# Moving one VectorE weight-split step behind the emptying of a PSUM bank in a split-precision projection

**Profiler page.** One profiled execution on the slowest core, in us unless ns is written; L12 is line 12 of the kernel. 1 busy time (PEld: TensorE's weight loads), 2 busy tenths in 40 slices (PEclk: granted clock), 3 DMA queues, 4 the chain that ended last, 5 costly groups with the idle time before them and its releaser, 6 DMA issues. The chain is left out here.

```text
span 1608.7 us, 23934 instructions
## 1 busy us (share of the span) xinstructions
PE 1455.6 (90%) x9314; PEld 808.9 (50%) x9314; DVE 758.8 (47%) x1621; ACT 493.4 (31%) x987; POOL 100.4 (6%) x242
## 2 busy tenths in 40 slices
PE   7999999888799899998779998998999969999996
PEld 4586533222375554322227876787663327756332
DVE  1656432222434635222226655764674337587433
ACT  3222211111215402111125655665312126651211
POOL 0000011100000001110101001000001101000110
PEclk9999999999999999999999999998999999999999
DMA  9985589999862186999997551435187994518796
GB/s 366 372 342 215 230 338 421 420 421 421 367 262 112 53 361 260 421 420 421 421 423 282 199 203 40 157 132 192 38 366 303 420 423 170 233 46 331 327 420 272
DMA packets 62399, 467.31 MB, mean 290 GB/s; under 512 B 7696, under 2 KB 15808, under 8 KB 17472
## 3 DMA queue, kind: packets, MB, share of 16 engines
q1 hardware_dynamic: 62272, 465.59, 71.5%
HBM read 462.81 MB, written 2.76 MB: 289 GB/s over the span
## 5 line engine op out<-in xcount | busy, mean ns | idle before, releaser
L1564 PE MATMUL PS<-ring,catT 128*32 128x512 f32 x3072 | 347.4, 594 | 36.2 <-issue 27.6
L793 PE MATMUL PS<-w_split,h_split 128*128 128x512 f32 x1152 | 271.6, 395 | 6.6 <-DVE w_split L878 6.6
L793 PEld LDWEIGHTS PS<-w_split,h_split 128*128 128x128 f32 x1152 | 214.6, 189 | 57.0 <-DVE w_split L878 8.4
L1564 PEld LDWEIGHTS PS<-ring,catT 128*32 128x32 f32 x3072 | 99.6, 109 | 253.1 <-issue 253.0
L1587 PE MATMUL PS<-ring,hidden_cols 128*32 128x512 f32 x1472 | 167.0, 593 | 32.2 <-issue 26.8
L878 DVE TENSOR_TENSOR w_split<-ring,w_split 128x512 fp32r<-128x512 f32 x192 | 133.3, 709 | 68.1 <-ACT w_split L826 67.6
L826 ACT CAST w_split<-ring 128x512 fp32r<-128x512 f32 x192 | 118.0, 619 | 105.7 <-PE PS L793 105.1
L1713 ACT ACTIVATE hidden_rows<-PS 128x256 f32<-128x256 f32 x48 | 18.4, 384 | 393.4 <-PE PS L1564 393.4
L1587 PEld LDWEIGHTS PS<-ring,hidden_cols 128*32 128x32 f32 x1472 | 50.2, 109 | 143.0 <-issue 143.0
L413 DVE SCALAR_TENSOR_TENSOR ada_part<-ring,silu_c,ada_part 128x768 f32<-128x768 f32 x98 | 99.8, 1019 | 3.4
L484 PE MATMUL PS<-ring,catT 128*128 128x512 f32 x224 | 99.1, 602 | 1.0 <-PEq L986 1.0
(11 more groups left out here) (410 smaller groups left out, 1745.5 us busy)
## 6 DMA issues: line engine op xcount, KB each, us to landing
ring<-in_moe SPq DMA_DIRECT2D x284, 1024.0 KB, 18.5
ring<-in_w_ada SPq DMA_DIRECT2D x16, 3072.0 KB, 12.4
ring<-in_a_w_in SPq DMA_DIRECT2D x23, 2048.0 KB, 12.6
ring<-in_b_w_in SPq DMA_DIRECT2D x8, 2048.0 KB, 22.7
ring<-in_a_w_out SPq DMA_DIRECT2D x2, 3072.0 KB, 11.4
ring<-in_b_w_out SPq DMA_DIRECT2D x2, 3072.0 KB, 9.8
ring<-in_w_mem_kv SPq DMA_DIRECT2D x2, 2048.0 KB, 12.3
first_down<-in_moe SPq DMA_DIRECT2D x4, 1024.0 KB, 11.3
```

What stands on the lines that cost most here:

```text
L793: last = nc.tensor.matmul(PS[:, 2 * (i % 2) + t, :], hs[:, hp, k, t * P:(t + 1) * P], wk[:, (KT * i + k) % splits, wp, :], start=k == 0 an ...
L1564: last = nc.tensor.matmul(PS[lanes, 4 + i % 2, :].rearrange("p (g f) -> p g f", g=2), xf[:, i % 2, k, lanes], gate_up_weights(2 * i + q % ...
```

**Timings so far.**

| | before |
|---|---|
| time, median of 3 runs | 1616.87 us (1610.42 to 1619.67) |
| profiled execution: time | 1610.42 us |
| profiled execution: span | 1608.7 us |
| TensorE (PE) busy | 1455.6 us, 90% |
| VectorE (DVE) busy | 758.8 us, 47% |
| ScalarE (ACT) busy | 493.4 us, 31% |
| mean granted TensorE clock | 0.977 of full speed |

**Task.**

```python
def dilated_mixer(h, w_in, w_out, q_gain, k_gain, rel_bias):
    proj = (h @ w_in).reshape(b, s, A_N_GROUPS, 3, A_HEADS_PER_GROUP, HEAD_DIM)
    for g, (window, dil) in enumerate(A_DILATED):
        q = rmsnorm(proj[:, :, g, 0], q_gain) * ATTN_SCALE
        k = rmsnorm(proj[:, :, g, 1], k_gain)
        v = proj[:, :, g, 2]
...
def forgetting_mixer(h, w_in, f_bias, w_out, q_gain, k_gain):
    proj = h @ w_in
    qkv = proj[..., :3 * B_WIDTH].reshape(b, s, 3, B_HEADS, HEAD_DIM)
    log_f = jax.nn.log_sigmoid((proj[..., 3 * B_WIDTH:] + f_bias).astype(jnp.float32))
    q = rmsnorm(qkv[:, :, 0], q_gain) * ATTN_SCALE
    k = rmsnorm(qkv[:, :, 1], k_gain)
```

**Patch.** In each job's part of the VectorE program, the low part of the sixth chunk of the next job (k = 5) was made ahead of `take`, and those of k = 6 and 7 behind it. Now all three are made behind it, and in one job of the forgetting call behind the first half of the side work too (`side.vector_first`, four operations for the forget gate). The instructions are otherwise the same.

```diff
                             nc.vector.tensor_tensor(zh, zh, stat[:, 3, c].unsqueeze(2).to_broadcast([P, TT * 512 // hd, hd]),
                                                     ALU.mult).then_inc(normed.sem, 1)
-                        low(i + 1, range(splits + 2, splits + 3))
                         if i - 1 in turns:
                             take(turns.index(i - 1))
                         if side is not None and i == 2:
                             side.vector_first(dve)
-                        low(i + 1, range(splits + 3, KT))
+                        low(i + 1, range(splits + 2, KT))
                         low(i + 2, range(0, splits))
                         if side is not None and i == 2:
                             side.vector_last(dve)
```

**After the run.** The kernel now needs 0.53% more time.

The changed kernel takes 1628.2 us (median of 11 runs, 1622.23 to 1633.34) beside 1619.67 us for the kernel before in the same comparison: a ratio of 1.0053, 95% interval 1.0034 to 1.0073. It is slower by about half a per cent, some 8.5 us.

The account below looks back on a forecast made before the run. TensorE was taken to set the pace in the three projection calls. Losses of 3 us in 11 ordinary jobs and 0.7 each in two special ones, 4.4 us, gave 1621 us, 8 times in 10 between 1614 and 1627.

Parts of the forecast that it names:

- a loss of 4.4 us in 13 jobs: Three projection calls: later low parts of chunk 5 cost 3 + 0.7 + 0.7 = 4.4 us, or 0.3%.
- the size of the slack: Dilated job: chunk 5's low part, ready at 905.19, has at most 0.48 us until ScalarE is freed at 905.67.
- the term of 11 ordinary jobs x 0.27 = 3 us: Five jobs per dilated call, one in the forgetting call: the later end overruns the slack by 0.2 to 0.3 us each.
- TensorE sets the pace of these calls: Projection calls: TensorE is busy 212.98 of 225 us around the first two, with no later idle time to return a loss.
- Chunks 6 and 7 catch up: Within a job: a chunk keeps TensorE 1.33 us and its low part takes half of that, so later chunks recover.
- The two special jobs of the forgetting call: Job with the side work reaches chunk 6 0.7 us later; the next, already waiting for chunk 5, takes the whole 0.68.
- Nobody was waiting for the earlier emptied bank: Turned PSUM bank: its next writer is a transposition about a job later, so earlier emptying gains nothing.
- The strongest way to a slower end: All touched jobs: no slack helps, 13 x 0.74 = 9.6 us, 1626.5 us; chance 0.20 of slower by over 0.5%.

**Why the prediction was wrong: the slack ahead of chunk 5.**

The prediction was 1621 us, no change within half a per cent, from a loss of 4.4 us in 13 jobs; the kernel came out at 1628.2 us beside 1619.67, 0.53% slower (0.34 to 0.73%). Of the 7.2 us between 1628.2 and 1621, 2.8 are the starting point (the kernel before took 1616.87 us as a median of 3 runs, 1619.67 as one of 11); the other 4 are the loss, 8.5 us instead of 4.4.

**The main cause.** A job goes through eight weight chunks, 0 to 7, and TensorE needs VectorE's low part of each. In the changed kernel VectorE empties a PSUM bank (0.68 to 0.74 us) ahead of the low part of chunk 5, which TensorE then waits for. From the start of one job's transpositions to the next job's, the ten touched jobs of the two calls for the dilated attention grew from 11.95 to 12.49 us each on average, and the three of the call for the forgetting attention by 0.5, 0.8 and 0.6 us: 7.3 us in all, of 8.5 us measured. With the emptying moved behind chunk 7, and the three low parts still together, the dilated jobs took 11.94 us again and the time was 0.998 of before (0.9957 to 1.0002).

**The step that failed is the size of the slack.** The prediction took chunk 5's low part to have up to 0.48 us to spare in the kernel before: in one dilated job it ended at 905.19, and ScalarE, which waits for TensorE to finish chunk 4, was released at 905.67. But that release isn't when TensorE wants chunk 5. The weight loads of the same job had the answer: TensorE resumed its weight loads at 902.61 and made 30 of them in 6.67 us without a break, so the six of chunk 5 began two chunks later, at 902.61 + 2 x 1.33 = 905.28. The slack was 0.09 us. Three kernels, each traced once, measured it. One small instruction ahead of chunk 5's low part in the order of before, a delay of 0.28 us, cost 0.20 us per job (0.08 free); the change's delay of 0.66 us cost 0.56 (0.10 free); emptying and four small instructions, 1.74 us, cost 1.69 (0.05 free). So the term of 11 ordinary jobs x 0.27 = 3 us was in truth 11 x 0.54 = 5.9 us. (By the prediction's own delay of 0.66 to 0.74 us and slack of 0.48, a job would have lost 0.18 to 0.26 us, a little under the 0.27 that it entered.)

The trace suggests a reason for the 0.39 us between the two readings. Weight loads run ahead of the matmuls: in the changed kernel the loads broke off for 0.68 us while the matmuls beside them show only 0.26 us of idle time. The release, on the other hand, comes after chunk 4's last matmul. The Trainium skill says of the first, on the page "TensorE: Matmul & The Clock Gate" (Step-by-step: what each phase is for), that LDWEIGHTS can be pulled ahead of matmuls in flight while matmuls keep their order; the two gaps, 0.68 and 0.26 us, fit that. Of the second the Trainium skill says, on the page "Perfetto Trace Analysis" (Per-engine timelines), that a matmul's semaphore is pushed once PSUM has acknowledged its writes; the release 0.39 us behind the first load of the next chunk agrees in direction, and no run here splits it into its parts.

**The steps that held.** TensorE sets the pace of these calls and has no later idle time: from the last measured transpositions of the first dilated call to the first of the second it is 91.11 us in the kernel before, 91.07 in the changed one and 91.12 with the largest delay, so no lengthening is given back there (the one further job of the call with the new order, which has no heads, costs nothing), and 17.0 us put into the dilated calls made the kernel 0.88% slower (0.56 to 1.20%; 17.0 us is 1.05%). Chunks 6 and 7 catch up: TensorE's loads of chunks 5 to 7 ran in one piece, 18 in 3.96 us. The two special jobs of the forgetting call (the one with the side work for the forget gate, and the next) were priced well, 0.7 and 0.7 us against 0.8 and 0.6: there TensorE waited for VectorE already, no slack had to be read, and the small delay of 0.28 us came in whole (0.29 in either). For the first, the two times that the prediction took apart give 0.64 rather than 0.7. Nobody was waiting for the earlier emptied bank: with the emptying two low parts later than in the kernel before, the jobs were no longer.

**The strongest way to a slower end** was named as no slack at all with 0.74 us in all 13 jobs, 9.6 us. It came nearer to the measured 8.5 us than the 4.4 forecast. The slack was indeed nearly none, but the delay is the distance from start to start, 0.60 to 0.66 us, and about 0.09 us of it was free in the eleven ordinary jobs; the jobs' sum was 7.3 us.

**What is not explained.** The measured 8.5 us are 1.2 us more than the jobs show, inside the interval (5.5 to 11.8 us). The changed kernel timed again gave 0.49% (0.26 to 0.71%) with 7.2 us in its jobs. With the change in the dilated calls alone, the jobs took 5.2 us more and yet the ratio was 0.9995 (0.997 to 1.002). Those runs had a higher mean granted clock than the runs of the kernel before beside them, 0.9720 against 0.9695; at equal clock they are an estimated 3.4 us slower (1.7 to 5.1). The remaining 1.8 us, and why the clock differs from one execution to the next, stay open.

**What to carry to other kernels.**

An engine that is busy half the time can still be late: ask at which instruction its result is wanted, and by how much it is early there. Read that moment from the consumer's own rows (for TensorE the weight loads, counted from where they last resumed), not from when a third engine sees the work before it done. In a loop where the bound engine runs without a break, put work that nobody waits for behind the parts that it is about to need, and multiply a missing tenth of a microsecond by the number of jobs.

**What the runs showed of the hardware.**

The idle time that the profile gives the matmuls understates such a stall: in the changed kernel's dilated job it was 0.26 us, the weight loads showed 0.68 us, and the job grew by 0.56 us. The distance between two like instructions of successive jobs was the safe measure: 11.93 to 11.98 us in all ten dilated jobs of the kernel before.

Whole runs of one kernel scatter with the mean granted TensorE clock: the kernel before took 1612.58 us at 0.976 of full speed and 1630.17 us at 0.964, a spread of twice the effect that was looked for. A comparison of medians is safer with the clocks of the runs beside it.
